# Softmax gate applied as a second scalar of the probability scaling, in a two-layer hybrid attention kernel

**Profiler page.** How to read it: one execution, slowest core, us unless ns; L and a number is a source line. 1 busy time by engine, 2 the same in 40 slices (tenths; PEclk the granted TensorE clock), 3 DMA queues, 4 the chain that set the end, 5 groups by cost and what they waited for, 6 DMA issues and landing times.

```text
span 1402.4 us, 19807 instructions
## 1 busy us (share of the span) xinstructions
PE 1305.6 (93%) x6690; PEld 1053.8 (75%) x6690; DVE 729.7 (52%) x1160; ACT 641.1 (46%) x1155; POOL 65.6 (5%) x153
## 2 busy tenths in 40 slices
PE   5997878999999999999999978799999999999995
PEld 5995555678888888888889755566888888887884
DVE  6435477735555555533362446775355555554333
ACT  4335466725454454422352636575345445443232
POOL 1003001001000000000000401100000000000000
PEclk9999999999999999999999999999999999999998
DMA  6330100033333333322133110001233333333311
GB/s 206 104 96 2 60 1 1 16 120 88 90 90 94 111 95 90 120 90 90 52 102 104 45 61 1 1 16 33 89 105 90 106 104 90 90 102 109 101 48 60
DMA packets 121492, 107.69 MB, mean 77 GB/s; under 512 B 3874, under 2 KB 110980, under 8 KB 121424
## 3 DMA queue, kind: packets, MB, share of 16 engines
q1 hardware_dynamic: 119200, 102.71, 24.1%
q0 software_dynamic: 1360, 3.45, 0.9%
q10 hardware_dynamic: 864, 0.66, 0.1%
HBM read 104.71 MB, written 2.10 MB: 76 GB/s over the span
## 4 chain that ended last, share of the span: by engine, by line
PE 82%; DVE 6%; issue 5%; ACT 5%; DMA 1%; SPq 0%; DVEq 0%; ACTq 0%
PE ps L1269 23%; PE ps L1271 23%; PE ps L1270 23%; PE ps L1429 3%; PE ps L1407 2%; PE ps L1464 2%; ACT probs L778 2%; DMA raw<-in_w_in_dram 1%; PE ps L1413 1%; DVE x L976 1%; ACT probs_t L788 1%; PE ps L1414 1%; DVE probs L1082 1%; PE ps L1453 1%; PE ps L1505 1%
## 5 line engine op out<-in xcount | busy, mean ns | idle before, releaser
L1269 PE MATMUL ps<-ht_hi,w_hi 128*128 128x512 f32 (+2 forms) x776 | 298.5, 385 | 18.8 <-DVE v_operand L1106 5.5
L1271 PE MATMUL ps<-ht_hi,w_lo 128*128 128x512 f32 (+2 forms) x776 | 297.2, 383 | 0.0
L1270 PE MATMUL ps<-ht_lo,w_hi 128*128 128x512 f32 (+2 forms) x776 | 297.0, 383 | 0.0
L532 DVE TENSOR_TENSOR w_lo<-raw,w_hi 128x1024 fp32r<-128x1024 f32 (+4 forms) x196 | 218.0, 1140 | 110.9 <-ACT w_hi L525 102.9
L525 ACT ACTIVATE w_hi<-raw 128x1024 fp32r<-128x1024 f32 (+4 forms) x196 | 186.6, 983 | 109.2 <-PE ps L1271 103.8
L1214 DVE SCALAR_TENSOR_TENSOR conv<-ps,cols,conv 128x510 f32<-128x510 f32 (+1 forms) x176 | 127.6, 745 | 180.0 <-ACT conv L880 174.0
L1269 PEld LDWEIGHTS ps<-ht_hi,w_hi 128*128 128x128 f32 x776 | 146.2, 188 | 51.3 <-issue 22.4
L1271 PEld LDWEIGHTS ps<-ht_hi,w_lo 128*128 128x128 f32 x776 | 146.4, 189 | 27.9
L1270 PEld LDWEIGHTS ps<-ht_lo,w_hi 128*128 128x128 f32 x776 | 146.3, 189 | 27.3
L1269 PE MATMUL ps<-w_hi,ht_hi 128*128 128x430 f32 (+1 forms) x392 | 147.8, 377 | 6.1 <-DVE ht_lo L963 5.4
L1270 PE MATMUL ps<-w_lo,ht_hi 128*128 128x430 f32 (+1 forms) x392 | 145.3, 371 | 0.0
(11 more groups left out here) (174 smaller groups left out, 1595.1 us busy)
## 6 DMA issues: line engine op xcount, KB each, us to landing
raw<-in_ffn_w_up_dram SPq DMA_DIRECT2D x88, 512.0 KB, 4.2
raw<-in_ffn_w_down_dram SPq DMA_DIRECT2D x44, 512.0 KB, 3.6
raw<-in_w_in_dram SPq DMA_DIRECT2D x32, 430.0 KB, 3.4
raw<-in_w_out_dram SPq DMA_DIRECT2D x16, 512.0 KB, 4.7
raw<-in_nsa_cmp_w_dram SPq DMA_DIRECT2D x8, 512.0 KB, 4.2
x<-in_x_dram SPq DMA_DIRECT2D x4, 512.0 KB, 6.2
out_dram<-probs SPq DMA_DIRECT2D x4, 512.0 KB, 2.6
raw<-in_mla_w_uq_dram SPq DMA_DIRECT2D x4, 384.0 KB, 3.4
```

The source lines that it names most:

```text
L532: last = nc.vector.tensor_tensor(d(w_lo)[:, :, d0:d1], r(raw)[:, :, r0:r1], d(w_hi)[:, :, d0:d1].bitcast(F32), ALU.subtract)
L1269: mm(o, lhs[0], rhs[0], start=start, stop=False)
L1270: mm(o, lhs[0], rhs[1], start=False, stop=False)
L1271: return mm(o, lhs[1], rhs[0], start=False, stop=stop)
```

**Starting point.**

| what | value |
|---|---|
| time, median of 3 runs | 1406.0 us |
| profiled execution, its own time | 1404.06 us |
| its span | 1402.4 us |
| TensorE busy | 1305.6 us (93%) |
| VectorE busy | 729.7 us (52%) |
| ScalarE busy | 641.1 us (46%) |
| NSA units of layer 1, 188 to 290 us: TensorE / VectorE / ScalarE busy | 87.89 / 71.06 / 65.59 us of 102 |
| NSA units of layer 2, 874 to 976 us: TensorE / VectorE / ScalarE busy | 87.67 / 71.02 / 65.08 us of 102 |

**Task.**

```python
gates = sigmoid(gate_logits + gate_bias)           # per token, head and branch
o_cmp = softmax(q k_cmp) v_cmp
o_slc = masked_softmax(q k_sel) v_sel
o_win = masked_softmax(q k_win) v_win
o = gates[..., 0:1] * o_cmp + gates[..., 1:2] * o_slc + gates[..., 2:3] * o_win
```

**Modification.** For NSA units the reciprocal of the row sum was multiplied by the gate in a small product (128x2) of its own, and the scaling read the product as its one per-partition scalar. After the change the scaling reads two per-partition scalars, the reciprocal and the gate, and multiplies by both. The tile rgate is dropped, and the number of dve_chain steps of a layer is counted accordingly.

```diff
-        rgate = sb("rgate", [P, 4, 2])
...
-            ch.per_layer = 2 * T + 3 + U_MLA + 2 * U_NSA + 6 + FT
+            ch.per_layer = 2 * T + 3 + U + 6 + FT
...
                     v.reciprocal(rinv[:, u % 4, :], rsum[:, u % 4, :]).then_inc(dve_chain, 1)
                     dve.wait_ge(dve_chain, ch.next())
-                    r = rinv
-                    if u >= U_MLA:
-                        i, pair, branch = unit(u)
-                        c = BR * 2 * (pair - H // 2) + 1 + branch
-                        tt(rgate[:, u % 4, :], rinv[:, u % 4, :], gates[:, i, c:c + BR + 1:BR],
-                           ALU.mult).then_inc(dve_chain, 1)
-                        dve.wait_ge(dve_chain, ch.next())
-                        r = rgate
+                    i, pair, branch = unit(u)
                     for s in range(2):
-                        last = v.tensor_scalar(probs[:, u % 3, s, 0:n], probs[:, u % 3, s, 0:n],
-                                               r[:, u % 4, s:s + 1], None, ALU.mult)
+                        pr, ri = probs[:, u % 3, s, 0:n], rinv[:, u % 4, s:s + 1]
+                        if u < U_MLA:
+                            last = v.tensor_scalar(pr, pr, ri, None, ALU.mult)
+                        else:
+                            c = BR * (2 * (pair - H // 2) + s) + 1 + branch
+                            last = v.tensor_scalar(pr, pr, ri, gates[:, i, c:c + 1], ALU.mult, ALU.mult)
                     last.then_inc(p_done, 1)
```

**Effect.** The edit hardly moved the run time (-0.44%).

The changed kernel takes 1399.7 us (median of 11 runs, 1397.17 to 1404.22), the kernel before 1406.03 us (11 runs, 1403.68 to 1408.83). The ratio is 0.9956, with a 95% interval of 0.9948 to 0.9965: 6.2 us less, outside the range that was forecast. The profiled execution took 1398.38 us, over a span of 1396.7 us.

What follows compares the result with a forecast made beforehand. In the NSA units the chain of waits was taken to run mostly through TensorE and ScalarE. Gains of 0.08 to 0.19 us at five places in two layers, likeliest 1.2 us together, gave 1404.8 us, between 1401.5 and 1407.5.

Steps and rivals of the forecast that it cites:

- The change acts in the NSA units: NSA units, about 102 us of each layer: the removed product counts only where the chain passes through VectorE, not 64 times.
- The product with its gap: Five short rgate pieces on layer 1's chain, 0.17 us each, worth 0.19 us each with the issue gap behind.
- the second scalar: Two scalings per NSA unit: a scalar costs at most 0.056 us, so 0 to 0.11 us on both.
- five places per layer: Short rgate pieces on the chain, in each of two layers: 0.08 to 0.19 us gained at each.
- the two places per layer where GpSimd holds VectorE up: Two long rgate pieces on layer 1's chain, one 1.66 us: scaling held up in rgate's place, nothing counted.
- The sum of these: Gain at five places in each of two layers: 0.8 to 1.9 us, likeliest 1.2 us.
- The way to a slower kernel: NSA scalings at twice 0.52 ns per element: net 0.2 us at say 12 units per layer, 1411 us; slower chance 0.13.

**Why the prediction was wrong.**

The main cause of the gain is an address. Dropping the 32-byte tile moved the feed-forward tiles g_hi and g_lo from 96 to 64 bytes past a multiple of 128, and the 1056 matmuls of the down projections, which load them as weights, started every 228.8 ns instead of every 233.3. From its first matmul to its last each of the two projections went from 123.5 to 121.3 us, 4.5 us in all, and back to 123.5 when the changed kernel kept the unused tile. The old arithmetic with only the tile put elsewhere measured 0.9970 of the time before (0.9959 to 0.9982), about 4.2 us of the 6.2; with g_hi and g_lo moved up by 32 bytes, to a multiple of 128, the old kernel measured 0.9964 and 226.7 ns. With them moved by 64 bytes, which leaves them off a multiple of 64, it measured 1.0007 and 233.3 ns.

The forecast was 1404.8 us, in a range of 1401.5 to 1407.5; it came to 1399.7. Step by step:

- "The change acts in the NSA units", the gated attention units, and the removed product is worth its time only where the chain of waits passes through VectorE. This step failed. It counted only instructions, and put the deleted tile at nothing without a reason. The change acts most in the down projection, where VectorE has nothing to do with the end: TensorE was busy 90.00 of 90 us there, before and after.
- The product with its gap was put at 0.19 us and the second scalar at 0 to 0.11 us per unit, so 0.08 to 0.19 us gained at each of five places per layer. The trace gives 0.08 us where VectorE was free: the second scalar cost 59 ns in each of two scalings, 0.12 us, just above the most that was allowed for, so the gain came out at its lower end.
- Nothing was counted for the two places per layer where GpSimd holds VectorE up. The scaling was held up in the product's place, as forecast, but the term was mis-sized: at the first of them VectorE needed 0.93 us after the end of GpSimd's multiply and now needs 0.75, 0.18 us less, as the product no longer stands between the release and the scalings.
- The sum of these, 0.8 to 1.9 us with 1.2 likeliest, was a sum for the arithmetic. With the change made and the unused tile kept in its place the kernel took 1404.21 us, a ratio of 0.9995 (0.9985 to 1.0005): 0.7 us, not told from nothing, nor from 1.2. At the full clock the traces give about 1.6 us, an estimate, inside the forecast. So the part that was forecast was sound in size, and the larger part was not forecast at all.
- The way to a slower kernel, that the scaling loses its rate with two scalars, did not come: from 128 to 384 elements each still costs 0.52 ns.

Placement and arithmetic measured alone come to 4.2 and 0.7 us by the ratios, 4.9 in all, and to 4.8 and 1.3 us by the medians; the change gave 6.2 us with an interval from 4.9 to 7.3. What is between them is within the intervals.

**What to carry to other kernels.**

A change that drops, adds or resizes a tile also moves every tile allocated behind it, so read the new start addresses beside the diff, and look for stretches where another engine than the edited one became faster with no wait removed. Where TensorE is busy without a gap, try starting its weights at a multiple of 128 bytes: here, with fp32r weights of 128 columns, that was worth 6.6 of 233.3 ns per 512-column matmul, against 4.5 at the 64 bytes past one that the change came to by luck. No run here shows it for other types and shapes, and the change was not run with its weights at a multiple of 128. To know what an edit itself does, run it once with the old tile kept as an unused placeholder, and the placement once with the old code.

**What the runs showed of the hardware.**

- The start address of the weights sets the spacing of matmuls by fp32r weights of 128 columns: 233.3 ns at 32 or 96 bytes past a multiple of 128, 228.8 at 64, 226.7 at 0. Why the address costs time is not shown. The records of the weight loads themselves hardly differ, 72.28 us for 387 and 73.85 us for 394, 187 ns each; only the starts show it. The Trainium skill (TensorE: Matmul & The Clock Gate, Back-to-back issue gap) says that weight load and matmul together set the spacing in such a stream. The spacing that moved with the weights' address alone agrees with that. The same section gives about 131 ns for 512 columns; here it is 226.7 at best, and the measurement decides.
- The Trainium skill (SBUF — State Buffer, Specifications (TRN2)) gives lines of 16 bytes and a penalty for crossing to a new one. All the starts here are multiples of 32 bytes, so by that figure the placements would be alike; the traces show three different spacings, and the measurement decides.
- A second per-partition scalar cost VectorE 59 ns per instruction, at 0.52 ns per element as before.
- VectorE's product of two columns took 1.65 us instead of 0.16 while GpSimd's multiply of 1.92 us ran, and the two scalings that took its place were held as well, 2.32 us for both. The Trainium skill (SBUF — State Buffer, SBUF: two separate sides) describes a port pair that GpSimd's instructions and some of VectorE's, those with two inputs in SBUF among them, lock against each other for a whole instruction. The trace agrees: the product reads two tiles in SBUF, and VectorE came free at 210.96 us, when GpSimd's multiply had ended at 210.95. Not all of VectorE's work waited: the reciprocal just ahead, with one input, started at 209.12 us inside the same multiply and took 0.15 us, as it does elsewhere (mean 157 ns).
